# A decoder layer with a mixture of experts: where the expert results are gated and summed, and where the first head pair is prepared

**Profile.** The page is one execution under the profiler, slowest core; times in us unless marked ns, Lnnn a source line. Parts: engine busy times, 40 slices in busy tenths (PEclk is TensorE's granted clock), DMA queues, the critical chain, the costliest instruction groups (busy, mean ns, idle before and its releaser), DMA issues. The chain is left out here.

```text
span 1436.3 us, 18614 instructions
## 1 busy us (share of the span) xinstructions
PE 1336.5 (93%) x6666; PEld 1101.1 (77%) x6666; DVE 858.0 (60%) x987; ACT 726.8 (51%) x820; POOL 211.3 (15%) x161
## 2 busy tenths in 40 slices
PE   8899999999789998999999799999999999999970
PEld 5778888888688887787887588888888888888850
DVE  4401111610266563655346698888888888888875
ACT  5412111222176665212433577777777777777730
POOL 0200000000193000000000222222222222222100
PEclk9999999999999999999999899999999999999995
DMA  6221111221201001353532899999999999999958
GB/s 221 81 103 67 46 57 44 88 102 52 95 33 31 0 0 46 111 146 123 170 132 81 344 367 376 373 376 378 375 384 380 382 383 379 379 378 377 369 203 351
DMA packets 78524, 300.95 MB, mean 210 GB/s; under 512 B 17808, under 2 KB 19216, under 8 KB 53904
## 3 DMA queue, kind: packets, MB, share of 16 engines
q1 hardware_dynamic: 62352, 268.89, 50.6%
q0 software_dynamic: 9216, 16.80, 3.1%
q10 hardware_dynamic: 6912, 14.68, 2.6%
HBM read 277.26 MB, written 39.85 MB: 221 GB/s over the span
## 5 line engine op out<-in xcount | busy, mean ns | idle before, releaser
L1504 DVE TENSOR_TENSOR moe_w_lo<-raw,moe_w_hi 128x2048 fp32r<-128x2048 f32 x192 | 430.7, 2283 | 43.2 <-ACT moe_w_hi L1500 43.2
L1500 ACT CAST moe_w_hi<-raw 128x2048 fp32r<-128x2048 f32 x192 | 356.5, 1909 | 8.2 <-DMA raw<-in_w_exp_gate_dram 6.7
L166 DVE TENSOR_TENSOR w_in_lo<-w_in_raw,w_in_hi 128x1024 f32 (+1 forms) x26 | 31.9, 1225 | 230.6 <-ACT w_in_hi L156 229.3
L106 PE MATMUL proj_acc_ps<-w_in_hi,h_hi 128*128 x384 | 149.6, 389 | 0.0
L107 PE MATMUL proj_acc_ps<-w_in_hi,h_lo 128*128 x384 | 149.4, 389 | 0.0
L108 PE MATMUL proj_acc_ps<-w_in_lo,h_hi 128*128 x384 | 149.4, 389 | 0.0
L1474 POOL DMA_INDIRECT y_scratch<-moe_y,moe_y_row_of x32 | 59.3, 1853 | 416.1 <-ACT moe_y L1571 416.1
L106 PE MATMUL moe_gate_ps<-moe_w_hi,moe_xt_hi 128*128 128x512 f32 x256 | 103.8, 405 | 2.0 <-DVE moe_xt_lo L1494 2.0
L106 PE MATMUL moe_up_ps<-moe_w_hi,moe_xt_hi 128*128 128x512 f32 x256 | 103.6, 405 | 0.0
L106 PE MATMUL moe_y_ps<-moe_w_hi,moe_ht_hi 128*128 128x512 f32 x256 | 101.6, 397 | 2.1 <-DVE moe_ht_lo L1551 2.1
L108 PE MATMUL moe_y_ps<-moe_w_lo,moe_ht_hi 128*128 128x512 f32 x256 | 101.7, 397 | 0.0
(11 more groups left out here) (278 smaller groups left out, 2590.8 us busy)
## 6 DMA issues: line engine op xcount, KB each, us to landing
raw<-in_w_exp_gate_dram SPq DMA_DIRECT2D x64, 1024.0 KB, 9.7
raw<-in_w_exp_up_dram SPq DMA_DIRECT2D x64, 1024.0 KB, 8.0
raw<-in_w_exp_down_dram SPq DMA_DIRECT2D x64, 1024.0 KB, 7.7
w_in_raw<-in_w_in_dram SPq DMA_DIRECT2D x30, 512.0 KB, 3.5
merge_gate<-gates_scratch SPq DMA_DIRECT2D x32, 256.0 KB, 3.4
gates_scratch<-proj_staged ACTq DMA_DIRECT2D x24, 256.0 KB, 2.4
moe_w_hi<-y_scratch SPq DMA_DIRECT2D x6, 1024.0 KB, 10.8
norm_x<-in_x_dram SPq DMA_DIRECT2D x8, 512.0 KB, 11.1
```

Source lines behind the costliest of these rows:

```text
L106: nc.tensor.matmul(out, a_hi, b_hi, start=first, stop=False)
L166: eng.tensor_tensor(self.lo[:, c % 2, q * self.SL:(q + 1) * self.SL, :], self.raw[:, q % 2] if raw is None else raw, self.hi[:, c % 2, q * ...
L1500: self.nc.scalar.copy(self.w_hi[:, h, :], self.raw[:, h, :]).then_inc(self.w_hi_done[h], 1)
L1504: eng.tensor_tensor(self.w_lo[:, h, :], self.raw[:, h, :], self.w_hi[:, h, :].bitcast(F32), ALU.subtract).then_inc(self.w_lo_done[h], 1)
```

**Starting point.**

| what | value |
|---|---|
| times of three runs | 1440.46, 1437.11, 1440.53 us |
| the profiled execution | 1438.14 us |
| its span | 1436.3 us |
| TensorE busy, of the span | 1336.5 us, 93% |
| VectorE, ScalarE, GpSimd busy | 858.0, 726.8, 211.3 us |
| DMA: read and written | 277.26 MB, 39.85 MB |

**Reference program.**

```python
h = rmsnorm(x, norm1_g)
q, k, v, u, gate_a, gate_p = split(h @ w_in)          # 512, 512, 512, 512, 1024, 1024 wide
q, k = rmsnorm per head (8 heads of 64)
attn = mixture of three causal dilated windows, (128,1) (512,4) (2048,16)
y_a = attn @ w_attn_out;  y_p = pool_mixer(u) @ w_pool_out
x = x + (sigmoid(gate_a) * y_a + sigmoid(gate_p) * y_p) @ w_o
h2 = rmsnorm(x, norm2_g)
# top-1 of 4 groups, then top-2 of its 8 experts, for each token
gate = g_gate * top_p / sum(top_p)
y[token] += gate * ((silu(h2 @ w_gate[e]) * (h2 @ w_up[e])) @ w_down[e])   # for both experts e
out = x + y
```

**Change tried.** Two things. First, the expert results: GpSimd cuts each gate into three f16 pieces and multiplies them by the one-hot table of chosen experts; TensorE turns that into a gate for each row of each block (16 matmuls of 96 columns behind the first block), VectorE joins the pieces, and `copy_y` scales each result row by its gate. The rows are then added to the output in DRAM by an indirect DMA with `compute_op=ALU.add`, each one after the one before it has landed; the router stage writes x straight to the output. The scratch tensors for x and for the results, and the sum behind the loop, are left out, and the preparation of further blocks moves into the conditional part. Second, the tensors of a head pair are laid out so that they can be written during `project`: in the projection's last chunk the first pair is staged (VectorE), transposed (TensorE, before tiles 2 and 5) and split (ScalarE, VectorE); `project` leaves its last gate stores to be waited for at the end of `attend`.

```diff
+class HeadPair:
+    def __init__(self, nc, below):
+        self.nc = nc
+        with nc.sbuf_tensor("pair_below", [P, below // 4], F32, side="left"), ExitStack() as place:
+            t = Scope(nc, place, "pair")
+            self.q_split = t.sb("q_split", [P, 2, S], F32R)
+            self.k_hi = t.sb("k_hi", [P, 2, S], F32R)
+            self.k_lo = t.sb("k_lo", [P, 2, S], F32R)
+            self.masked = t.sb("masked", [P, 2, S])
+            self.prob = t.sb("prob", [P, 2, S])
+            self.qk_st = t.sb("qk_st", [P, 2, TT, 2, 2, HD])
+        self.SIZE = 5 * 2 * S + 2 * TT * 4 * HD
...
+    def stage_qk(self, dve, qkv, rqk, hp, s, twice):
+        wait(dve, self.qk_turned, hp * 8)
+        self.nc.vector.tensor_tensor(
+            self.qk_st[:, s, :, :, twice],
+            qkv[:, s, :, bass.ds(hp * P, P)].rearrange("p t (a e) -> p t a e", a=2),
+            rqk[:, s, :, bass.ds(hp * 2, 2)].unsqueeze(3).to_broadcast([P, TT, 2, HD]),
+            ALU.mult).then_inc(self.qk_staged, 1)
+    def turn_qk(self, pe, score, hp, a, s):
+        pe.wait_ge(self.qk_staged, hp * 4 + s * 2 + 2)
+        for t in range(TT):
+            half = t // (TT // 2)
+            if a and t % (TT // 2) == 0:
+                pe.wait_ge(self.qk_lo_done, hp * 8 + s * 2 + half + 1)
+            last = self.nc.tensor.transpose(score[s][:, t * P:(t + 1) * P],
+                                            self.qk_st[:, s, t, a].rearrange("p two e -> p (two e)"), self.ident[:])
+            if t % (TT // 2) == TT // 2 - 1:
+                last.then_inc(self.qk_turned, 1)
+    def qk_upper(self, act, score, hp, a, s):
+        for half in range(2):
+            cols = slice(half * NW, (half + 1) * NW)
+            act.wait_ge(self.qk_turned, hp * 8 + a * 4 + s * 2 + half + 1)
+            self.nc.scalar.activation((self.q_split, self.k_hi)[s][:, a, cols], score[s][:, cols], ACT.Copy,
+                                      scale=self.scale_g[:, s:s + 1]).then_inc(self.qk_hi_done, 1)
+    def qk_lower(self, dve, score, hp, a, s):
+        low = slice(HD, P) if s == 0 else slice(0, P)
+        hi, lo = (self.q_split, self.q_split) if s == 0 else (self.k_hi, self.k_lo)
+        for half in range(2):
+            cols = slice(half * NW, (half + 1) * NW)
+            dve.wait_ge(self.qk_hi_done, hp * 8 + a * 4 + s * 2 + half + 1)
+            self.nc.vector.scalar_tensor_tensor(
+                out=lo[low, a, cols], in0=score[s][low, cols], scalar=self.scale_g[low, s:s + 1],
+                in1=hi[low, a, cols].bitcast(F32), op0=ALU.mult, op1=ALU.subtract).then_inc(self.qk_lo_done, 1)
...
                 for t in range(TT):
+                    if not more and t in (3, 6):
+                        act.wait_ge(hp.g_scaled, 2)
+                        for s in range(2):
+                            hp.qk_upper(act, score, 0, t // 6, s)
...
-            for b in range(2):
-                act.wait_ge(stored[b], 16 * TT // 2 * (CH - 3))
...
+            hp.scale_norms(dve)
+            dve.wait_ge(hp.g_scaled, 2)
+            dve.wait_ge(rstd_done, 1)
+            dve.wait_ge(projected, 8 * (CH - 1))
+            for s in range(2):
+                for twice in range(2):
+                    hp.stage_qk(dve, qkv, rqk, 0, s, twice)
+            for a in range(2):
+                for s in range(2):
+                    hp.qk_lower(dve, score, 0, a, s)
...
-            def tokens_first(c):
+            def tokens_first(c, turns=()):
                 for t in range(TT):
+                    if (t - 2) // 3 in turns and t % 3 == 2:
+                        for s in range(2):
+                            hp.turn_qk(pe, score, 0, (t - 2) // 3, s)
...
-            pe.wait_ge(c_loaded, 48)
-            for a in range(2):
-                for s in range(2):
-                    turn_qk(0, a, s)
...
-    def store_y(self, pool, i, b, n, column):
-        stored_due = held_value(pool, n * 16)
-        wait(pool, self.stored[b], stored_due)
-        self.nc.gpsimd.tensor_copy(self.y_row_of[b][:], self.y_idx[:, bass.ds(column, 1)]).then_inc(self.y_row_ready, 1)
-        rows_due, copies_due = held_value(pool, i + 1), held_value(pool, i + 1)
+    def add_y(self, pool, i, b, n, column, previous):
+        previous_due = held_value(pool, previous[1] * 16)
         pool.wait_ge(self.rows_cleared, 1)
-        pool.wait_ge(self.y_row_ready, rows_due)
-        pool.wait_ge(self.y_copied, copies_due)
-        pool.indirect_dma_start(out=self.y_dram,
-                                out_offset=bass.IndirectOffsetOnAxis(ap=self.y_row_of[b][:, 0:1], axis=0),
-                                in_=self.y[:, b, :], in_offset=None, bounds_check=2 * S - 1, oob_is_err=False
-                                ).then_inc(self.stored[b], 16)
+        wait(pool, self.stored[previous[0]], previous_due)
+        self.nc.gpsimd.tensor_copy(self.out_row_of[b][:], self.row_idx[:, bass.ds(column, 1)]
+                                   ).then_inc(self.out_row_ready, 1)
+        due, copied_due = held_value(pool, i + 1), held_value(pool, i + 1)
+        pool.wait_ge(self.x1_stored, 16 * TT)
+        pool.wait_ge(self.out_row_ready, due)
+        pool.wait_ge(self.y_copied, copied_due)
+        pool.indirect_dma_start(out=self.out,
+                                out_offset=bass.IndirectOffsetOnAxis(ap=self.out_row_of[b][:, 0:1], axis=0),
+                                in_=self.y[:, b, :], in_offset=None, bounds_check=S - 1, oob_is_err=False,
+                                compute_op=ALU.add).then_inc(self.stored[b], 16)
...
-        self.nc.scalar.copy(self.y[:, b, :], self.y_ps[:].rearrange("p c n -> p (c n)")).then_inc(self.y_copied, 1)
-def x1_into_raw(sp, x, blocks_done, x1_dram, raw, loaded, times):
-    tiles = x1_dram.rearrange("(h t p) d -> h p t d", h=4, p=P)
-    for h in range(4):
-        sp.wait_ge(x.w_lo_done[h], blocks_done)
-        sp.dma_start(raw[:, h, :].rearrange("p (t d) -> p t d", d=D), tiles[h]).then_inc(loaded, 16)
-    sp.wait_ge(loaded, 16 * 4 * times)
+        self.nc.scalar.activation(self.y[:, b, :], self.y_ps[:].rearrange("p c n -> p (c n)"), ACT.Copy,
+                                  scale=self.gate_rows[:, bass.ds(i, 1)]).then_inc(self.y_copied, 1)
...
+            def cut_gates():
+                link = Chain(pool, cut_chain)
+                rest = gates[:].rearrange("p k t -> p (k t)")
+                pool.wait_ge(gates_done, 1)
+                for n in range(PIECES):
+                    link(nc.gpsimd.tensor_copy(gate_piece[:, n], rest))
+                    if n < PIECES - 1:
+                        link(nc.gpsimd.tensor_tensor(rest, rest, gate_piece[:, n], ALU.subtract))
+                        link(nc.gpsimd.tensor_scalar(rest, rest, STEP, None, ALU.mult))
+                pool.wait_ge(blank_read, 1)
+                for n in range(PIECES):
+                    nc.gpsimd.tensor_tensor(gate_hot[:, :, :, n * E:(n + 1) * E].rearrange("p k t e -> p (k t) e"),
+                                            r.chosen[:].rearrange("p k t e -> p (k t) e"), wide(gate_piece[:, n], E),
+                                            ALU.mult).then_inc(gates_cut, 1)
...
-            act.wait_ge(x1_loaded, 16 * 4)
-            for t in range(TT):
-                act.wait_ge(added, t + 1)
-                act.dma_start(out[0, t * P:(t + 1) * P, :], x1[:, t, :]).then_inc(out_stored, 16)
-            act.wait_ge(out_stored, 16 * TT)
...
+            def join_gates(ps, cols, n):
+                piece = [ps[:, j * n:(j + 1) * n] for j in range(PIECES)]
+                link(v.tensor_copy(gate_low[:, cols], piece[2]))
+                link(v.scalar_tensor_tensor(out=gate_low[:, cols], in0=gate_low[:, cols], scalar=1.0 / STEP, in1=piece[1],
+                                            op0=ALU.mult, op1=ALU.add))
+                v.scalar_tensor_tensor(out=gate_rows[:, cols], in0=gate_low[:, cols], scalar=1.0 / STEP, in1=piece[0],
+                                       op0=ALU.mult, op1=ALU.add).then_inc(gates_held, 1)
...
-            for h in range(4):
+            for h in range(2):
                 x.w_lower(dve, 0, h)
+            x.x_lower(dve, 0, 0)
             weights_of_tokens()
-            x.x_lower(dve, 0, 0)
+            for h in range(2, 4):
+                x.w_lower(dve, 0, h)
             step(0, first=True)
             ahead(1, 1)
+            dve.wait_ge(gates_tabled, 1)
+            join_gates(gate_ps, slice(0, E), E)
...
-            for t in range(TT):
-                dve.wait_ge(y_loaded[t], 16)
-                y = y_of(t)
-                for k, done in ((0, first), (1, added)):
-                    v.scalar_tensor_tensor(out=x1[:, t, :], in0=y[:, k, :], scalar=gates[:, k, t:t + 1],
-                                           in1=x1[:, t, :], op0=ALU.mult, op1=ALU.add).then_inc(done, 1)
-                    if k == 0:
-                        dve.wait_ge(first, t + 1)
...
+            pe.wait_ge(gates_cut, PIECES)
```

(161 more changed lines are left out.)

67 lines of the change are left out of this document (30 added, 37 removed).

**Forecast.** In the expert loop TensorE was taken as busy without a gap and the DMA engines 0.98 busy, two nearly equal limits. Sum: 1440.5 - 34 (tail) - 5 (seam) + 12 (loop) + 1.5 (loop start) = 1415 us, 8 in 10 between 1400 and 1431.

**Outcome.** Run time went down by 0.51%.

| kernel | median, us | runs | ratio to before | 95% interval |
|---|---|---|---|---|
| before, beside it | 1440.01 | 6 | 1 | |
| the whole change | 1431.47 (1428.02 to 1434.62) | 6 | 0.9949 | 0.9933 to 0.9964 |
| the whole change, once more | 1434.32 (1428.91 to 1438.15) | 7 | 0.9955 | 0.9938 to 0.9973 |

The kernel is faster by about half a per cent: 8.5 us, and 4.8 us in the second measurement, which stands beside 1439.09 us for the kernel before. The forecast was 1415 us, 25 us less than before. The profiled execution of after took 1434.62 us, the slowest of its six, with a span of 1432.8 us.

The account below looks back on a forecast made before the run.

Parts of the forecast that it names:

- net 5 less: Seam between projection and attention: first masked maximum 10 us earlier, less 5 us for transposes moved into the projection.
- The tail: Behind the expert loop: loads, weighted sums and output stores go, ending near 1402 us, 34 us less.
- The landing: Behind the expert loop: the last add, once issued (1.7 us), lands in an estimated 4 to 5 us.
- the end of the program: Behind the last add's landing: the program has to close, with no size of its own stated.
- The loop: Expert loop: adds also read output rows, 22 us more DMA work; idle time takes 10, 12 us remain.
- The dearer rival: Expert loop: an accumulating scatter costs four times a plain one, 56 us more there, 1459 us; chance of slower 0.07.
- The start of the loop: Start of the expert loop: gate table delays TensorE about 3 us, earlier split gives back 1.5; 1.5 us more.

**Why the prediction was wrong.**

The forecast was 1415 us, and 1431.5 were measured: faster, as forecast, but by a third of the size. The main cause of the gain is the sum behind the expert loop that is gone; the main causes of its small size are that the addition in the scatters slows the loop by 15 us, and that the other half of the change, the early preparation of the first head pair at the seam between projection and attention, brings nothing at all. Each half alone: the adds 1428.6 us, the seam 1441.6 us, beside 1438.75 for the kernel before.

**The step that failed: "net 5 less" at the seam.** The prediction took the first masked maximum 10 us earlier, less 5 us for the moved transposes, as a gain of the kernel. Up to the maximum the step held, and more: it came 9.4 us earlier in the profile of the whole change and 7.6 with the seam alone, and that with the transposes in it. Counted from the first gate store of the projection's last chunk it was 7.0 us in both, and the transposes cost 3.5. What failed is that it ended the sum at the head of the stage. The attention has a second chain: GpSimd sums the pooling branch from the landing of its own load until about 441 us, and only then copies the values of the second head pair. Before, TensorE reached that point 1.1 us too early; after, 7.7 us too early, and then ran at 1.2 GHz for 16 us. The stop eats the lead by itself: of the five profiles with a stop of 6.6 to 7.7 us, three were back at 2.4 GHz from 450 us on, and in them the attention ended at 565.4 to 567.0 us, where before it ended at 565.8. In the other two the clock stayed at 1.2 GHz for 16 to 18 us, and it ended at 570.5 and 571.8. With that copy placed ahead of the last pooling sums, the whole change took 1425.0 us instead of 1431.5 or 1434.3, the clock was at 2.4 GHz from 442 to 460 us, and the attention ended 5.5 us earlier than before. That is also 3.7 us less than the adds alone, most of the 5 us of the forecast, but the intervals of the two ratios (0.9870 to 0.9918 and 0.9912 to 0.9963) just overlap. Up to 1.1 us of it could be the moved copy's own, as TensorE waits that long without the early preparation; the moved copy without the preparation wasn't measured. The row that warned was there, TensorE's wait of 1.1 us for those values at 443.67 us in the trace of before: a short wait of the critical engine for one with a schedule of its own says that the second chain has no slack, and that whatever the critical engine gains ahead of it becomes a longer wait.

**The tail: 34 us forecast, 28.3 measured.** The landing was right: 4 to 5 us estimated behind an issue of 1.7, and the last bytes moved 5.6 us after the issue began. The prediction named the end of the program and gave it next to nothing. Between the last byte of a scatter from GpSimd's queue and the end of the span lie 7 us, where before, with the last stores issued by ScalarE, there was about 1. Putting the wait behind the conditional part changed the tail by 0.8 us. The cause is open.

**The loop: 12 us forecast, 15.2 measured.** The mechanism and nearly the size were right: 22 us more DMA work forecast, 22.8 measured (the queue's share went from 3.1 to 4.7% of the span), of which idle time took less than the 10 us granted it. With the addition left out of the scatter, and everything else in place, a block took 18.02 us as before and the kernel 1414.8 us. The dearer rival, an add at four times a plain scatter, did not come; the adds cost half as much again as gathers and plain scatters together, so about twice the plain scatters alone. The Trainium skill, "DMA: Bandwidth & Descriptors", section "SDMA does more than copy", describes an add in the DMA engines as a reduction of two streams. By its time the trace agrees: 22.8 us more for 8.4 MB of rows. That these bytes are read is inferred, as the profile counts 264.67 MB read from HBM with and without the addition. The same page of the Trainium skill, section "Where 436 GB/s comes from", sets about 358 GB/s, half of what a memory stack gives two cores, as the limit of a core's transfers with HBM. Here, with one core running, the kernel before moved 373 GB/s over 480 us of its loop and 371 GB/s over 30 us of its tail, so the measurement decides.

**The start of the loop: 1.5 us forecast, 2.7 measured.** GpSimd takes 11 us for cutting the gates and filling their table (5.1 us of it in three products over 512 columns), and TensorE waits 2.2 us for the joined gates.

**The clock was no term at all.** In the first half of the kernel the profiles of the kernels with the early preparation show more time at 1.2 GHz than those without it. Where the merge stage opens the granted clock was 1.00 in 10 us before and 0.66 with the seam alone; here the two rows:

```profile
566.00:576.00 10.00, 8.68 (x31) 5.85 (x32) 2.09 (x3) 2.46 (x4) 0.00 (x0) 1.00 0.72 188
```
```profile
567.00:577.00 10.00, 9.14 (x26) 7.09 (x27) 1.52 (x2) 1.27 (x2) 0.00 (x0) 0.66 0.57 157
```

That is at most 3.4 us of full speed lost (34% of 10 us), and the kernel with the earlier copy shows the same clock. From the attention's last split to the opening of the expert stage passed 224.3 and 224.5 us in the two profiles without the early preparation, and 225.7 to 228.4 in the six with it: 1 to 4 us more, in stages that the early preparation doesn't touch. So part of what the seam gains is lost again there. Why these stretches differ, when the work in them is the same, was only seen, not explained. The Trainium skill, "TensorE: Matmul & The Clock Gate", Part 1, says that the array runs at half rate by default and that activity releases it. The 0.50 behind the 7.7 us stop agrees with that, though behind the same stop another execution had 0.75 and was back at 1.00 after 8 us.

**What to carry to other kernels.**

When the head of a stage is shortened, look up every engine that runs beside it on a schedule of its own and ask when its next product is needed: the gain ends at the first one that isn't earlier too, and a stop there can cost TensorE its clock besides, as in two of five profiles here. The accumulating scatters here cost as much as one more pass over their bytes (22.8 us on top of some 22), and with the DMA engines already busy 98% of the time two thirds of that, 15.2 us, went into the span. The tail that ends in a scatter from GpSimd closed 6 us later than the one that ends in a plain store, for a cause that is open, so the shorter tail was worth less than its instructions add up to.

**What was not expected of the hardware.**

- 7.0 us between the last byte of a scatter and the end of the span, adding or not (6.0 with the last wait behind the branch), against about 1 us where plain stores came last.
- The same kernel's runs spread by its granted clock: 1428.0 us at a mean of 0.983, 1434.6 us at 0.976. A difference of 4 us between two kernels of this kind may be the clock's; compare the clock first.
- The last add moved its bytes for 3.5 us with the DMA engines otherwise idle, the plain scatter of the same rows for 1.5.
